# Last head, last pair, projections and embedding in another order, and five stages without their closing products

### What does this kernel compute?

```python
def reference(x, p, ...):                      # x (1, 1024, 1024), p (2, 1, 1024, 256), float32
    for i in range(2):
        y = gdn_mixer(x, ...) if i == 0 else fox_mixer(x, ...)   # 8 heads of gated DeltaNet; 16 heads of attention
        x = layer_norm(DN_ALPHA * x + y, ln_g[i], ln_b[i])
        gate = sigmoid(x @ ple_w_gate[i])
        x = x + gate * (p[i] @ ple_w_proj[i])
    return x
# gdn_mixer: h = x @ w_in; causal convolution, SiLU, unit-norm q and k; chunked delta rule; rms_norm * SiLU(z); @ w_out
# fox_mixer: h = x @ w_in; rms_norm of q and k; causal softmax with forgetting; * SiLU(z); @ w_out
```

### What does the change do?

- gdn, last round: VectorE instead of GpSimd makes the low part of the first tile and of the first four of the eight weight rows (the other rows and tiles stay on GpSimd); the rows' steps change. The addition of the squares is two instructions of half the width, and each of the two column sums waits for its own half.
- m0 and m1: tile i + 3 is split behind the moments of tile i, where before tile i + 2 was split at the head of round i. In m0 the first row of the embedding's weights is split ahead of the first tile.
- e0 and e1: the flips of tile 2 come before the last products of tile 0, and their splits ahead of the first sigmoid; a table is loaded ahead.
- fa, last round: ScalarE copies weight rows 4 to 6 and a tile behind the first two exponentials instead of ahead of them; GpSimd's order follows.
- The closing products of m0, e0, fv, fa and m1 are gone.

```diff
-OUT_ROWS = tuple(range(10, 26, 2))
+OUT_ROWS = (10, 10, 14, 14, 16, 18, 20, 22)
+DVE_ROWS = 4
@@ gdn, SyncE
             for k in range(3, KT):
-                sp.wait_ge(out_low, k - 2)
+                if k - 3 < DVE_ROWS:
+                    sp.wait_ge(first_out_low, k - 2)
+                else:
+                    sp.wait_ge(out_low, k - 2 - DVE_ROWS)
                 load_out(k)
@@ gdn, GpSimd
-                if s in O_PARTS:
+                if s in O_PARTS[1:]:
...
-                        step(pool.tensor_tensor(eg[:], eg[:], q_squares(p), ALU.add), o_added)
+                        for half in (slice(0, HALF), slice(HALF, T)):
+                            step(pool.tensor_tensor(eg[:, half], eg[:, half], q_squares(p)[:, half], ALU.add), o_added)
@@ gdn, TensorE
-                    pe.wait_ge(o_added, p + 1)
-                    column_sums((w0[:, 0:HALF], w0[:, HALF:T]), eg, o_summed)
+                    column_sums((w0[:, 0:HALF], w0[:, HALF:T]), eg, o_summed, o_added, 2 * p)
@@ gdn, VectorE
+            def out_work(s):
+                if s == O_PARTS[0]:
+                    dve.wait_ge(o_high, 1)
+                    step(dve.tensor_tensor(w_lo[:, 0, 0:H - 1], o_t[:, 0:H - 1, 0:P], w_hi[:, 0, 0:H - 1].bitcast(F32),
+                                           ALU.subtract), first_o_low)
+                for k in range(DVE_ROWS):
+                    if s == OUT_ROWS[k]:
+                        dve.wait_ge(out_high, k + 1)
+                        step(dve.tensor_tensor(xl[:, k], out_raw(k), xh[:, k].bitcast(F32), ALU.subtract), first_out_low)
@@ m0 and m1, VectorE (ScalarE alike)
+            if parts:
+                lead_row()
             for i, t in enumerate(turns):
-                if i and i + 2 < NT:
-                    o_part(i + 2)
...
                 step(dve.bn_aggr(moments[:, b], stats[:, b]), var_made)
+                if i + 3 < NT:
+                    o_part(i + 3)
@@ m0 and m1, TensorE
-            pe.wait_ge(mixed_made, 5)
-            warm_up(pe, c, out[0], 7 if parts else 6)
@@ e0 and e1, TensorE
-            flip_both("x1", 2)
+                if k == KT - 3:
+                    flip_both("x1", 2)
...
-            if not last:
-                pe.wait_ge(tanh_made, 2 * NT - 2)
-                warm_up(pe, c, gate[0], 12)
@@ e0 and e1, ScalarE (VectorE alike)
+                    nc.scalar.preload_act_table_set("sigmoid_and_others")
+            high_parts("x1", 2)
             sigmoid(0, 0)
-            high_parts("x1", 2)
@@ fv, TensorE
-            warm_up(pe, c, bank[NT - 1], 6)
@@ fa, TensorE
-            pe.wait_ge(part_taken, len(TILES))
-            warm_up(pe, c, unit, 6)
@@ fa, ScalarE
                 if it == PAIRS:
                     part_high(0)
-                    for k in range(ROWS):
+                    for k in range(4):
                         part_row(k)
-                    part_high(1)
...
                             exponent(p, e, 0)
                             exponent(p, e, 1)
+                        if it == PAIRS:
+                            for k in range(4, ROWS):
+                                part_row(k)
+                            part_high(1)
```

More of the change, by code:

```diff
@@ L281, in delta_net @@
         out_loaded, old_loaded = [sem(f"out_loaded{n}") for n in range(3)], [sem(f"old_loaded{n}") for n in range(2)]
+        first_o_low, first_out_low = sem("first_o_low"), sem("first_out_low")
         out_high, out_low, o_high, o_low = sem("out_high"), sem("out_low"), sem("o_high"), sem("o_low")
@@ L394, in _ @@
             for k in range(3, KT):
-                sp.wait_ge(out_low, k - 2)
+                if k - 3 < DVE_ROWS:
+                    sp.wait_ge(first_out_low, k - 2)
+                else:
+                    sp.wait_ge(out_low, k - 2 - DVE_ROWS)
                 load_out(k)
-            sp.wait_ge(out_low, KT)
+            sp.wait_ge(first_out_low, DVE_ROWS)
+            sp.wait_ge(out_low, KT - DVE_ROWS)
             after.start(sp)
@@ L412, in out_work @@
                                             w_hi[:, t % 2, 0:H - 1].bitcast(F32), ALU.subtract), o_low)
-                if s in OUT_ROWS:
-                    k = OUT_ROWS.index(s)
+                for k in range(DVE_ROWS, KT):
+                    if s != OUT_ROWS[k]:
+                        continue
                     pool.wait_ge(out_high, k + 1)
@@ L517, in part_work @@
                     t, cols = n // 2, slice(n % 2 * HALF, (n % 2 + 1) * HALF)
[L518 to L521, removed]
+                    if n < 2 and k < DVE_ROWS:
+                        pe.wait_ge(first_out_low, k + 1)
+                    elif n < 2:
+                        pe.wait_ge(out_low, k + 1 - DVE_ROWS)
+                    if k == 0 and t == 0:
+                        pe.wait_ge(first_o_low, 1)
+                    elif k == 0:
+                        pe.wait_ge(o_low, t)
                         if n >= 2:
@@ L529, in part_work, with column_sums @@
                         mm.then_inc(part_made, 1)
-            def column_sums(outs, src, signal):
+            def column_sums(outs, src, signal, ready=None, before=0):
                 for half, out in enumerate(outs):
                     ts = slice(half * HALF, (half + 1) * HALF)
+                    if ready is not None:
+                        pe.wait_ge(ready, before + half + 1)
                     mm = pe.matmul(out, c["ones"][:], src[:, ts], start=True, stop=True)
@@ L757, in out_work @@
                     step(act.activation(w_hi[:, t % 2, 0:H - 1], o_t[:, 0:H - 1, t * P:(t + 1) * P], ACT.Copy), o_high)
-                if s in OUT_ROWS:
-                    k = OUT_ROWS.index(s)
+                for k in range(KT):
+                    if s != OUT_ROWS[k]:
+                        continue
                     act.wait_ge(out_loaded[k % 3], 16 * (k // 3 + 1))
@@ L998, in _ @@
                         head_work(it - 1, s)
+                    if it == H:
+                        out_work(s)
                     if it == H and s in TAKE_PARTS and s < AT_O_SUMS:
@@ L1150, in _ @@
             for t in range(NT - 1):
-                if t and t + 2 < NT:
-                    o_part(t + 2)
+                if t + 3 < NT:
+                    o_part(t + 3)
                 act.wait_ge(var_made, t + 1)
@@ L1169, in o_part, with lead_row @@
                                            ALU.subtract), o_low)
+            def lead_row():
+                dve.wait_ge(lead_high, 1)
+                step(dve.tensor_tensor(lead_lo[:, 0], ring[:, 0], lead_hi[:, 0].bitcast(F32), ALU.subtract), lead_low)
             o_part(0)
@@ L1207, in _ @@
                 step(dve.scalar_tensor_tensor(x1[:, t], mixed[:, b], rstd[:, b:b + 1], shift[:], ALU.mult, ALU.add))
-                if i == LEAD_AT:
-                    dve.wait_ge(lead_high, 1)
-                    step(dve.tensor_tensor(lead_lo[:, 0], ring[:, 0], lead_hi[:, 0].bitcast(F32), ALU.subtract), lead_low)
+                if i == LEAD_AT and not parts:
+                    lead_row()
 HALVES = (slice(0, HALF), slice(HALF, D))
@@ L1424, in high_part @@
                 n = order[piece]
-                if piece[0] == "x1" and piece[1] >= 2:
+                if piece[0] == "x1" and piece[1] > 2:
                     act.wait_ge(gate_made, piece[1] - 1)
@@ L1591, in _ @@
                     last_moments()
+            low_parts("x1", 2)
             add(0, 0)
-            low_parts("x1", 2)
             add(0, 1)
@@ L2337, in _ @@
                     if it == PAIRS and e == 0:
-                        for k in range(1, 5):
+                        for k in range(1, 4):
                             part_row(k)
                     if it == PAIRS and e == 1:
-                        part_row(5)
-                        part_row(6)
+                        for k in range(4, ROWS):
+                            part_row(k)
                         part_low(1)
```

### What did one profiled run look like?

How to read it: one execution, slowest core, us unless ns; L and a number is a source line. 1 busy time by engine, 2 the same in 40 slices (tenths; PEclk the granted TensorE clock), 3 DMA queues, 4 the chain that set the end, 5 groups by cost and what they waited for, 6 DMA issues and landing times. The chain is left out here.

```text
span 1718.0 us, 28850 instructions
## 1 busy us (share of the span) xinstructions
PE 1664.7 (97%) x11168; PEld 1273.4 (74%) x11168; DVE 938.0 (55%) x1725; ACT 811.7 (47%) x1309; POOL 287.6 (17%) x237
## 2 busy tenths in 40 slices
PE   9999999999999989899999999999999999989998
PEld 6777777777777767778888788666666666678787
DVE  4747566675756634774474272344444444458633
ACT  4746455473745552142233342656556565532411
POOL 5213212221312161000000001222221221300000
PEclk9999999999999999999999999999999999999999
DMA  6211020311101031141122023111111101132311
GB/s 157 62 33 38 25 51 13 57 31 38 38 26 38 26 123 63 52 141 47 43 76 74 13 62 75 41 44 32 47 35 44 44 20 65 44 117 77 132 47 52
DMA packets 119943, 96.26 MB, mean 56 GB/s; under 512 B 19904, under 2 KB 103552, under 8 KB 119808
## 3 DMA queue, kind: packets, MB, share of 16 engines
q1 hardware_dynamic: 119808, 94.43, 19.1%
HBM read 85.92 MB, written 8.49 MB: 55 GB/s over the span
## 5 line engine op out<-in xcount | busy, mean ns | idle before, releaser
L458 PE MATMUL gdn_unit<-part_hi,weights_hi 128*128 128x512 f32 x496 | 225.4, 454 | 0.0
L460 PE MATMUL gdn_unit<-part_hi,weights_lo 128*128 128x512 f32 x496 | 195.3, 394 | 0.0
L459 PE MATMUL gdn_unit<-part_lo,weights_hi 128*128 128x512 f32 x496 | 194.0, 391 | 0.0
L2635 DVE CUSTOM_DVE_ANT_0 fa_probs<-fa_scores,fa_decay 128x896 f32<-128x896 f32 (+7 forms) x128 | 97.0, 758 | 119.7 <-PE fa_scores L2425 68.8
L892 DVE SCALAR_TENSOR_TENSOR x<-gdn_raw,gdn_taps,x 128x512 f32<-128x512 f32 x144 | 129.3, 898 | 24.8 <-ACT x L690 20.0
L2575 ACT ACTIVATE fa_probs_t<-fa_turned 128x512 f32<-128x512 f32 (+1 forms) x96 | 52.3, 545 | 142.3 <-PE fa_turned L2442 141.8
L422 POOL TENSOR_TENSOR weights_lo<-ring,weights_hi 128x1024 fp32r<-128x1024 f32 x31 | 75.2, 2424 | 251.0 <-ACT weights_hi L670 251.0
L1354 PE MATMUL e_gate<-e_w_hi,part_hi 128*128 128x512 f32 (+1 forms) x272 | 104.9, 386 | 4.5 <-DVE part_lo L1526 2.8
L460 PEld LDWEIGHTS gdn_unit<-part_hi,weights_lo 128*128 128x128 f32 x496 | 93.1, 188 | 20.8
L2554 ACT ACTIVATE fa_probs<-fa_probs,fa_top 128x896 f32<-128x896 f32 (+7 forms) x128 | 99.4, 777 | 17.3 <-DVE fa_top L2635 13.0
L458 PEld LDWEIGHTS gdn_unit<-part_hi,weights_hi 128*128 128x128 f32 x496 | 93.7, 189 | 15.7 <-issue 3.6
(11 more groups left out here) (391 smaller groups left out, 3701.6 us busy)
## 6 DMA issues: line engine op xcount, KB each, us to landing
ring<-in_gdn_w_in_dram SPq DMA_DIRECT2D x31, 512.0 KB, 4.1
ring<-in_fox_w_in_dram SPq DMA_DIRECT2D x20, 512.0 KB, 4.7
fa_decay<-c_rows_scratch SPq DMA_DIRECT2D x64, 128.0 KB, 3.0
e_more_raw<-in_ple_w_gate_dram SPq DMA_DIRECT2D x20, 256.0 KB, 5.8
gdn_g_bc<-g_rows_scratch SPq DMA_DIRECT2D x8, 512.0 KB, 8.5
ring<-in_fox_w_in_dram SPq DMA_DIRECT2D x16, 256.0 KB, 2.8
ring<-in_fox_w_out_dram SPq DMA_DIRECT2D x16, 256.0 KB, 3.9
m_old<-x_scratch SPq DMA_DIRECT2D x8, 512.0 KB, 3.5
```

Of the source, the lines that this page charges most:

```text
L458: pe.matmul(out, w_hi[:, j % 2, k, :], xh[:, k, ts], start=(k == 0), stop=False)
L459: pe.matmul(out, w_hi[:, j % 2, k, :], xl[:, k, ts], start=False, stop=False)
L460: mm = pe.matmul(out, w_lo[:, j % 2, k, :], xh[:, k, ts], start=False, stop=(k == KT - 1))
L2635: step(dve.tensor_tensor_reduce(probs[:, n % 3, blocks(e)], scores[head][:, blocks(e)], decay[:, head, blocks(e)], 1.0, 3e38, ALU.add, ALU ...
```

### What were the times without the change?

| | before |
|---|---|
| median of three runs | 1716.22 us (1715.26 to 1717.99) |
| the profiled execution's own time | 1719.67 us |
| its span | 1718.0 us |
| TensorE products (PE) busy | 1664.7 us, 97% |
| VectorE (DVE) busy | 938.0 us, 55% |
| ScalarE (ACT) busy | 811.7 us, 47% |
| GpSimd (POOL) busy | 287.6 us, 17% |
| mean granted clock of TensorE, share of full speed | 0.994 |

### What happened to the run time?

Faster: a run takes 0.85% less time than it did.

The changed kernel took 1702.63 us (median of four runs, 1701.31 to 1702.85), the kernel before 1717.11 us (1715.26 to 1719.27) beside it: 14.5 us less, a ratio of 0.9915 with a 95% interval of 0.9903 to 0.9927. The profiled execution took 1702.79 us.

What follows compares the result with a forecast made beforehand. TensorE, busy for 97% of the span, was taken as the bound; 2 + 3 + 4 + 2.5 + 2 - 2 = 11.5 us, cut to 9 us less for returning waits, gave 1707 us, range 1699 to 1718 us.

Steps and rivals of the forecast that it cites:

- the halves: DeltaNet rounds: seven waits for the added squares, 4.7 us, mostly go as the first column sum needs half the addition: 3 us.
- the attention: Attention: one of 17 waits for an exponential, 3.0 us, taken for the last pair's behind the copies: 2.5 us won.
- the projections: Both projection stages: three waits for the split tile, 6.0 us, lose about 4 us as the split moves ahead of normalisation.
- the embeddings: Both embedding stages: the two waits, 2.8 us in all, give 2 us.
- the charge for lost clock: Five stage ends without closing products: TensorE idles some microseconds at the barriers, which may cost clock; 2 us charged in all.
- The step that failed: Last DeltaNet round: the 4.4 us wait for the first low part shrinks, VectorE waits for row 3; 2 us won.
- the way to the slower side: Clock falls behind five idle ends, about 3 us each; row 3 stalls levels some 4 us: about 1722 us; slower 0.11.
- The discount: Whole sum: waits removed partly come back at the next one, so 11.5 us is forecast as 9 us.

Runs made afterwards that it cites:

- e0: Not a run but a stage of the kernel, the first embedding: 129.6 us in the kernel before, 128.2 us in the changed kernel.
- e1: Not a run but a stage of the kernel, the second embedding: 124.7 us in the kernel before, 124.0 us in the changed kernel.

### Why was the prediction right, and where its terms were not?

The time came out in the range and on the forecast side; 9 us were forecast and 14.5 measured. The parts, each measured alone, add up to the whole: 0.31% for the halves, 0.21% for the attention, 0.32% for the projections and 0.05% for the embeddings are 0.89%, or 15.3 us, against 0.85% for all together; each is good to about 0.1% either way, so that they add up within the noise. That the forecast came so near is in part luck, as its errors had opposite signs: one term gave nothing, while the charge for lost clock was not due and other terms were counted too low.

**The main cause** is that three groups of waits of TensorE, which is busy for 97% of the span, were taken away, and that most of their length, with some stretches at half the clock behind them, came back as shorter stages. Each was tested as the only change to the kernel before (1718.06 us): with the projections' tiles split ahead of the normalisation the kernel took 1713.42 us (ratio 0.9968, or 5.5 us), with the squares added in halves 1712.79 us (0.9969, or 5.3 us; 4.2 us in the trace up to the last DeltaNet round), and with the copies behind the first exponentials in the attention's last round 1714.18 us (0.9979, or 3.6 us).

**The halves** were counted at 3 us, two thirds of a listed wait of 4.7 us. The trace gave 4.2: the second half's addition is hidden under the first column sum but for at most 0.05 us, so nearly the whole wait counts. The Trainium skill (Perfetto Trace Analysis, section "Optimizing Scalar/DVE Operations") advises this for engines that are not saturated but cause bubbles on others: "breaking up instructions may allow work to be completed sooner". It speaks of ScalarE and VectorE; here it held on GpSimd, busy for 17% of the span.

**The projections** were counted at 4 us of a listed 6.0. The two projections gave 4.0 and 2.6 to 2.8 us. In the first one TensorE itself won 7.9 us, since a stretch at half the clock behind its wait of 3.4 us left the stage with the wait; VectorE's last norm then ended the stage, and half of it became idle time at the barrier, behind which the clock fell instead. In the second one the wait was 1.2 us, and 1.4 us more came from the end, where VectorE's last sums had followed TensorE's last product late: from the start of that product to the next stage it was 3.1 us before and 1.7 us after. The list of TensorE's waits can't show that term, and the prediction had none for it.

**The attention** was counted at 2.5 us, from the guess that the longest of its waits, 3.0 us, is the last pair's. It is, and the size was about right for the wait by itself. With the projections' order alone, which leaves this wait, the attention took 462.3 us; without the wait it took 460.0 us (the copies' order alone) and 460.1 us (the changed kernel with the closing products put back), and all three (one trace each) had one short stretch at half the clock at the attention's end: 2.2 to 2.3 us. What the term lacked is the clock. The kernel before had a longer stretch right behind the wait and took 464.0 us, the changed one had none in the attention and took 459.0 us.

**The step that failed** is the first: the earlier first low part in the last DeltaNet round was counted as 2 us won. With the rows and the first tile split on GpSimd again the kernel took 1702.4 us, no more than the changed one's 1702.6, although the wait of 4.4 us was back. The prediction named what eats the gain, VectorE standing at row 3 ahead of the first level's mask, and still left 2 us of it: in the trace that wait is 1.2 us, and in another run of the same order 1.5 us. What took the rest is not shown in full, as the clock differed between the runs. In the two rounds with a mean granted clock of 0.94 the new order took 81.7 us and the old 82.8; in the six with 0.96 the new took 80.8 us and the old 79.6 to 80.8. A gain of about 1 us can't be excluded; the 2 us were not there. The wait that was shortened was followed by a stage of short steps passed between TensorE and VectorE, and VectorE got more work in just that stage.

**The embeddings** were counted at 2 us; alone they gave 1.1 us between medians, with an interval from 2.4 us faster to 0.5 us slower, since 0.8 us came back as waits for the first sigmoid.

**The closing products** were charged with 2 us for a clock that might fall without them. With all five put back the kernel took 1703.2 us against 1702.6, and in the trace they cost 0.7 us, at the one end (the first embedding's) where they ended behind the other engines. The prediction had looked at one end only, that of the attention's values. Nor did they keep the clock: at the end of the first projection TensorE idled for over 4 us with or without them, and the granted clock fell in both; at the other four ends it stayed at 1.00 without them, where the way to the slower side had it fall behind each of the five.

**The discount** of 2.5 us on the sum, for waits that come back, was taken from every term. It was due in the last DeltaNet round, in full, and in the embeddings, in part; the halves, the projections and the attention kept their gain. Without it and without the charge for the closing products the sum was 13.5 us, close to the measured 14.5, with the missing 2 us of the DeltaNet rows made up by the under-counted halves and projections and by the clock.

### What carries over to other kernels?

Take each listed wait to the end of its stage: what it is worth depends on which engine ends the stage (7.9 us on TensorE were worth 4.0 in the first projection), and the last work of the other engines ahead of the barrier has to be read as its own term, on either side. An earlier start that is bought with more work on the engine of the following chain of short steps may be worth nothing; undoing that part alone shows it. Filler products at the end of a stage are worth a look in the timeline: they cost time where they end behind the other engines, and nothing here shows that they kept the clock.

### What did the runs show of the hardware that was not expected?

The granted clock is not a function of the kernel's waits alone. TensorE idled for the same 3.0 us in the attention's last round in the kernel before, where 0.50 followed (the level of 1.2 GHz), and in the kernel with the projections' order alone, where 1.00 followed (2.4 GHz) and a shorter stretch at 0.50 came only some 40 us later, at the attention's end, where TensorE had been busy for 4.6 of the 7 us before it. The attention took 464.0 us in the first and 462.3 us in the second. Between runs of the very same kernel this is visible in the whole: of the 32 runs of the kernel before beside the experiments, the six with a mean granted clock of 0.997 took 1714.99 to 1716.04 us and the seven with 0.994 took 1717.87 to 1721.07 us. The Trainium skill (TensorE: Matmul & The Clock Gate, section "What's actually happening") calls the number of slow matmuls at a kernel's start "run-variable"; these runs show the like for stretches inside a kernel. It follows that a part worth 2 us can't be read from the difference of two profiled spans, where such stretches come and go; the lengths of the stages that the edit doesn't touch show how much of a difference is theirs.
